# Routed experts as three fp32r products of leading parts and rests, with the tokens stationary and the weights streaming

## The chip, the cores and the metric

The kernel runs on one core of one Trainium2 chip. The metric is device microseconds (us) of one execution, the median of the runs shown. Engine names: PE is TensorE, PEld its weight loads, DVE is VectorE, ACT is ScalarE, POOL is GpSimd, and SPq is the queue in which SyncE issues its DMAs.

## What is computed

One layer of an encoder trunk over 512 tokens of width 1024, all float32: an attention sub-layer (a combined projection, two attention branches, gates, an output projection, a gated residual add), then a mixture of experts, then a last RMSNorm. The part that matters here is the second half:

```python
h = modulate(rms_norm(x, norm2_g[layer]), sh2, sc2)
idx, w = route(hf, w_router, router_bias)          # 8 of 64 experts for each token
# for each block of up to 128 tokens of one expert e:
(silu(xb @ w_exp_gate[e]) * (xb @ w_exp_up[e])) @ w_exp_down[e]   # 1024 -> 256 -> 1024
x = x + g2 * (routed * w + shared)                 # shared: one more such expert for all tokens
return rms_norm(x, final_norm_g)
```

An expert's weights are three matrices of 1 MB each. 64 experts and the overflow blocks (an expert with more than 128 tokens gets a second block) make 67 passes in this run.

## The kernel before

**The first half.** PE computes the projections, gates, branches and the output projection as three fp32r products each (`three`, L1417: leading part by leading part, leading part by rest, rest by leading part). ACT copies a unit of weights (128x2048) into fp32r, which is its leading part (`hi_weights`, L620), and POOL subtracts that from the unit to get the rest (`lo_weights`, L506).

**The step between.** After the output projection `norm2` (L1133) scales the rows on DVE, PE transposes them, and DVE and ACT apply scale `a2` and shift while they empty PSUM (`turned2`, L1142, and L756). POOL writes the scaled rows to DRAM (L532). Router logits, the top-k on DVE (L1173 to L1236), the rank products on PE (`ranks`, L1680), and the shared expert (`shared_tile`, L1670; its down product L1801 with ACT emptying at L808, and four stores into the DRAM sum at L425) lead to the experts.

**The experts, one pass e at a time.** All engines run their own program and meet at semaphores:

- SP loads gate, up and down of an expert into a ring of four experts in SBUF (`load_gate_up` L396, `load_down` L401). Gate and up of e+4 are loaded once the gate and up products of e are done, down of e+4 once the down product of e is done. A row of the gate load is 1 KB long, of the down load 4 KB (`expert_unit`, L357).
- POOL gathers the rows of expert e+5 (`gather`, L541) and then adds the output rows of e to the sum in DRAM (`add_rows`, L552). An add waits for the add before it (`added`), as both may touch one row.
- PE, in `pe_pass` (L1775): token numbers of e+5 (`tokens`, L1703), gate and up of e+1 (`gate_up`, L1728: weights stationary, the 128 tokens moving, fp32), the eight transposes of e+2 (`turn_tokens`, L1721), down of e (`down`, L1741: activations stationary, 512 columns of weights moving, fp32).
- DVE, in `dve_pass` (L1335): token numbers and weights (`indices`, L1267), the product of silu and up (L1295), half of the transposed tokens with scale and shift (`turn_x`, L1284), the next one-hot matrix (`one_hot`, L1261), and in the first five passes a part of the list of overflow blocks (`overflow_list`, L1297).
- ACT, in `act_pass` (L792): silu, the other half of the transposed tokens, and the two halves of the output times the routing weight (`weigh`, L786) into one of four buffers.

After 64 experts an overflow loop runs the remaining blocks; SP loads each of them when the down product before is done (L454). At the end SP waits for the last add, loads the sum (L461), and DVE and ACT form the residual and the final norm from `x_sb`, which has stayed in SBUF since the output projection.

Of the kernel before, what the change touches and what calls it, by code (L numbers as in the profile page):

```python
# [103 lines left out]
def build(nc, x_d, c_d, pos_d, n1_d, n2_d, w_ada_d, b_ada_d, w_in_d, b_in_d, lam_d, dag_d, sinks_d,  # L104
# [28 lines left out]
    sum_d = nc.dram_tensor("ffn_sum", (S, D), F32, kind="Internal").ap()  # L133

    with ExitStack() as ctx:
# [15 lines left out]
        split = same_space(*[(f"w_{'hi' if s % 2 else 'lo'}{s // 2}", UNIT) for s in range(12)])  # L151
        wring = sb("wring", 12 * UNIT)
# [6 lines left out]
        G = sb("G", 16 * S)  # L159
        O = sb("O", 8 * S)  # L160
        xg = sb("xg", 2 * D)[:, :].rearrange("p (b d) -> p b d", b=2)
        gate_b = sb("gate_b", D)
        gate2_b = sb("gate2_b", D)
        fng = gate_b
        bias_v = sb("bias_v", 640)
        wr = sb("wr", KD * N_EXP)[:, :].rearrange("p (k e) -> p k e", k=KD)

        hsT = [bias_v[:, 0:S], wr.rearrange("p k e -> p (k e)")]
        hact = sb("hact", 2 * KF * SLOTS)[:, :].rearrange("p (b k s) -> p b k s", b=2, k=KF)
# [32 lines left out]
        mixed = O[:, 0:2 * S].rearrange("p (b s) -> p b s", b=2)  # L202
        junk2 = O[:, 2 * S:4 * S]
        sg = [O[:, 2 * S:3 * S], O[:, 5 * S:6 * S]]
        sh_rows = hT.rearrange("p k s -> p (k s)").rearrange("p (t d) -> p t d", t=TT)
# [11 lines left out]
        logits_T = rt(4, 2 * TE)  # L217
        top8 = O[:, 3 * S:3 * S + TE]
# [24 lines left out]
        cact, a1, a2 = col(8), col(8), col(8)  # L243
# [16 lines left out]
        T_BANK, O_BANK, IDX_BANK, RANK_BANK = 6, 7, 6, 7  # L260
# [33 lines left out]
        xgT_done, xgT_dve, xgT_act = sem("xgT_done"), sem("xgT_dve"), sem("xgT_act")  # L294
        gu_done, dn_done = sem("gu_done"), sem("dn_done")
        silu_ready, hact_ready = sem("silu_ready"), sem("hact_ready")
        y_ready = sem("y_ready")
# [3 lines left out]

        ov_landed = [sem(f"ov_landed{q}") for q in range(6)]
        sd_done, sd_rows, sd_stored = sem("sd_done"), sem("sd_rows"), sem("sd_stored")
# [48 lines left out]
        RINGS = N_EXP // DEPTH  # L352
        OVER_PASSES = (MAX_OVER + DEPTH) // DEPTH

        total = wring[:, 0:TT * D].rearrange("p (t d) -> p t d", t=TT)
# [10 lines left out]
        def _(sp):  # L366
# [21 lines left out]

            sp.wait_ge(tile_done, tile_no["branch", 15] + 1)
# [3 lines left out]
            def load_shared(q, w, k):  # L393
                sp.dma_start(as_k(q, k), w.rearrange("(k p) n -> p k n", p=P)).then_inc(landed[q], 16)
# [13 lines left out]
            load_down(2, 2)  # L408
            sp.wait_ge(tile_done, tile_no["out", 2 * TT - 1] + 1)
            load_shared(10, w_su_d, KD)  # L410
            for j in (0, 1):
# [8 lines left out]
            load_gate_up(3, 3)  # L420
            sp.wait_ge(sd_done, 2 * TT)
            load_down(3, 3)
            for t in range(TT):
                sp.wait_ge(sd_rows, 2 * t + 2)
                sp.dma_start(sum_d[t * P:(t + 1) * P, :], sh_rows[:, t, :]).then_inc(sd_stored, 16)  # L425
# [22 lines left out]
            with sp.Fori(0, OVER_PASSES) as ii:  # L448
                with sp.If(DEPTH * ii < n_over):
                    for u in range(DEPTH):  # L450
                        i = DEPTH * ii + u
                        with sp.If(i < n_over):
                            e = sp.value_load(over_i[0:1, bass.ds(i, 1)], min_val=0, max_val=N_EXP - 1)
                            sp.wait_ge(dn_done, N_EXP - 1 + i)  # L454
                            for q, (w, k) in enumerate(((w_eg_d, KD), (w_eu_d, KD), (w_ed_d, KF))):
                                sp.dma_start(as_k(3 + 3 * (u % 2) + q, k),
                                             expert_unit(w, e)).then_inc(ov_landed[3 * (u % 2) + q], 16)

# [1408 lines left out]
```

## Time and profile before

| | us |
|---|---|
| median of 3 runs (1345.19 to 1346.88) | 1346.26 |
| the profiled execution, its own time | 1345.34 |
| its span, first to last instruction | 1343.5 |
| PE busy in the span | 1233.8 (92%) |
| DVE / ACT / POOL busy | 497.8 / 426.8 / 313.0 |

The chain that ended last lies on PE for 84% of the span: 36% on L1737 (gate and up) and 17% on L1747 (down). HBM was read for 309 MB and written for 41 MB. In the 40 slices of the page the DMA engines show 9 tenths from the 18th slice on, which is the expert stage, and PE 9 tenths as well.

In the rows, a timeline row gives the start in us, the length in us, engine, line, operation, output<-input, a count, and in brackets the idle time before it with its releaser. A row of a window gives its two ends and length, then for PE, PEld, DVE, ACT and POOL the busy us with the number of instructions, then the granted clock of PE (1.00 is full speed, 2.4 GHz), the DMA engines' busy share, and GB/s. A row on a DMA issue ends with the median us from issue to landing. A row of a group gives the count, then the busy time in us and the mean length of one in ns, then idle time before.

### The profile page before, as it was taken

What the parts mean: (1) busy time and instruction counts of PE and PEld (TensorE: products, weight loads), DVE (VectorE), ACT (ScalarE), POOL (GpSimd) and SP (SyncE); (2) the same over time, 40 slices, a digit from 0 to 9 for tenths busy, and PEclk for the clock granted to TensorE, in tenths of its full rate; (3) what the DMA queues carried; (4) which work ended last, traced back from release to release, by engine and by line L of the source; (5) the groups of instructions that cost most, each with busy time, mean ns of one, the idle gap of its engine ahead of it and who ended that gap; (6) DMA issues with size and microseconds to landing.
All of it is one profiled execution on the core that took longest, in us unless ns stands there. A gap on an engine that the chain in (4) does not pass through costs nothing.

```text
span 1343.5 us, 20644 instructions
## 1 busy us (share of the span) xinstructions
PE 1233.8 (92%) x7825; PEld 1005.7 (75%) x7826; DVE 497.8 (37%) x1207; ACT 426.8 (32%) x887; POOL 313.0 (23%) x200
## 2 busy tenths in 40 slices
PE   3789979889899999999999999999999999999891
PEld 3669866668688756888888888888888888887680
DVE  6723379877653361332222122222222222221114
ACT  2464624444531212222222222222222222222212
POOL 1343311212382010221222222212222222211210
PEclk9899999989999999999999999999999999999996
DMA  9333244335425276999999999999999998999663
GB/s 303 117 113 95 63 157 157 126 115 168 144 107 203 80 256 227 301 300 311 309 300 310 317 311 313 308 303 303 300 295 304 294 307 286 300 315 326 202 200 127
DMA packets 229607, 314.93 MB, mean 234 GB/s; under 512 B 15811, under 2 KB 197166, under 8 KB 229550
## 3 DMA queue, kind: packets, MB, share of 16 engines
q1 hardware_dynamic: 208829, 275.85, 61.0%
q0 software_dynamic: 20720, 38.31, 11.3%
q8 instruction: 37, 0.61, 0.2%
q14 instruction: 21, 0.16, 0.0%
HBM read 309.36 MB, written 41.42 MB: 261 GB/s over the span
## 4 chain that ended last, share of the span: by engine, by line
PE 84%; DVE 7%; DMA 4%; ACT 2%; SPq 2%; issue 1%; ACTq 0%; POOLq 0%; DVEq 0%
PE psum L1737 36%; PE psum L1747 17%; PE psum L1419 7%; PE psum L1421 6%; PE psum L1420 6%; PE psum L1725 4%; PE psum L1679 2%; DVE sums_onehot L904 2%; SPq L387 1%; DMA wring<-in_w_ada_dram 1%; PE psum L1801 1%; DMA wring<-in_w_in_dram 1%; DVE wring L1018 1%; DMA wring<-in_w_exp_up_dram 1%; PE psum L1512 1%
## 5 line engine op out<-in xcount | busy, mean ns | idle before, releaser
L1737 PE MATMUL psum<-G,wring 128*128 128x128 f32 x4288 | 497.1, 277 | 4.3 <-DMA wring<-in_w_exp_up_dram 1.7
L1737 PEld LDWEIGHTS psum<-G,wring 128*128 128x128 f32 x4288 | 486.7, 193 | 7.6 <-issue 7.6
L1747 PE MATMUL psum<-wring,hact 128*128 128x512 f32 x536 | 241.5, 593 | 3.0 <-DVE hact L1295 1.6
L1295 DVE TENSOR_TENSOR hact<-hact,psum 128x256 f32<-128x256 f32 x67 | 28.2, 421 | 498.6 <-ACT hact L783 498.6
L510 POOL TENSOR_TENSOR w_lo<-wring,w_hi 128x2048 fp32r<-128x2048 f32 x25 | 115.5, 4625 | 272.0 <-ACT w_hi L626 272.0
L1747 PEld LDWEIGHTS psum<-wring,hact 128*128 128x128 f32 x536 | 96.6, 190 | 99.9 <-issue 99.9
L783 ACT ACTIVATE hact<-psum 128x256 f32<-128x256 f32 x67 | 25.8, 385 | 408.2 <-PE psum L1737 408.2
L1419 PE MATMUL psum<-h_hi,w_hi 128*128 128x512 f32 x296 | 125.4, 424 | 24.2 <-DVE h_lo L956 7.3
L557 POOL DMA_INDIRECT ffn_sum<-G,idx_i x34 | 53.8, 1584 | 305.1 <-ACT G L790 286.7
L1421 PE MATMUL psum<-h_hi,w_lo 128*128 128x512 f32 x296 | 121.0, 409 | 0.0
L1420 PE MATMUL psum<-h_lo,w_hi 128*128 128x512 f32 x296 | 120.6, 407 | 0.0
L557 POOL DMA_INDIRECT ffn_sum<-xg,idx_i x33 | 52.3, 1583 | 289.4 <-ACT xg L790 281.3
L777 ACT ACTIVATE G<-psum,mod,small 128x128 f32<-128x128 f32 x268 | 100.7, 456 | 43.7 <-PE psum L1725 43.7
L1288 DVE TENSOR_SCALAR G<-psum,small,mod 128x128 f32<-128x128 f32 x268 | 91.6, 404 | 29.2 <-PE psum L1725 26.4
L1419 PEld LDWEIGHTS psum<-h_hi,w_hi 128*128 128x128 f32 x296 | 59.8, 202 | 38.8 <-issue 16.0
L547 POOL DMA_INDIRECT G<-xn_scratch,idx_i x67 | 69.4, 1036 | 77.9 <-DVE idx_i L1273 27.3
L1725 PE MATMUL psum<-ident,G 128*128 128x128 f32 x536 | 69.5, 273 | 0.0
L1421 PEld LDWEIGHTS psum<-h_hi,w_lo 128*128 128x128 f32 x296 | 58.6, 198 | 13.4
L1420 PEld LDWEIGHTS psum<-h_lo,w_hi 128*128 128x128 f32 x296 | 59.5, 201 | 11.8
L1725 PEld LDWEIGHTS psum<-ident,G 128*128 128x128 f32 x536 | 60.8, 141 | 1.1 <-issue 1.1
L626 ACT ACTIVATE w_hi<-wring 128x2048 fp32r<-128x2048 f32 x25 | 47.7, 1908 | 34.1 <-DMA wring<-in_w_in_dram 30.4
L904 DVE SCALAR_TENSOR_TENSOR sums_onehot<-wring,small,sums_onehot 128x256 f32<-128x256 f32 x132 | 58.3, 510 | 0.0
(244 smaller groups left out, 1225.6 us busy)
## 6 DMA issues: line engine op xcount, KB each, us to landing
wring<-in_w_exp_gate_dram SPq DMA_DIRECT2D x67, 1024.0 KB, 12.0
wring<-in_w_exp_up_dram SPq DMA_DIRECT2D x67, 1024.0 KB, 16.7
wring<-in_w_exp_down_dram SPq DMA_DIRECT2D x67, 1024.0 KB, 15.0
wring<-in_w_ada_dram SPq DMA_DIRECT2D x24, 1024.0 KB, 6.7
wring<-in_w_in_dram SPq DMA_DIRECT2D x9, 1024.0 KB, 5.7
wring<-in_w_gate_dram SPq DMA_DIRECT2D x8, 1024.0 KB, 5.6
x_sb<-in_x_dram SPq DMA_DIRECT2D x8, 512.0 KB, 8.1
wring<-in_w_out_dram SPq DMA_DIRECT2D x4, 1024.0 KB, 7.1
```

Source lines behind the costliest of these rows:

```text
L510: pool.tensor_tensor(split[q][:, :], slot(q), split[hi][:, :].bitcast(F32), ALU.subtract).then_inc(w_lo_ready, 1)
L547: pool.indirect_dma_start(out=x_exp[:, j % DEPTH, :], out_offset=None, in_=xn2_d[:, :], in_offset=bass.IndirectOffsetOnAxis(ap=idx_i[:, j: ...
L557: pool.indirect_dma_start(out=sum_d[:, :], out_offset=bass.IndirectOffsetOnAxis(ap=idx_i[:, j:j + 1], axis=0), in_=y_bufs[j % DEPTH], in_o ...
L777: ins = act.activation(xgT[:, b, k, :], bank(4, 2)[:, k * P:(k + 1) * P], ACT.Identity, bias=mod[:, 3 * KD + k:3 * KD + k + 1], scale=a2[: ...
L904: step(dve.scalar_tensor_tensor(out=acc, in0=w[:, k, :], scalar=cact[:, k:k + 1], in1=acc, op0=ALU.mult, op1=ALU.add))
L1288: ins = dve.tensor_scalar(xgT[:, b, k, :], bank(4, 2)[:, k * P:(k + 1) * P], a2[:, k:k + 1], mod[:, 3 * KD + k:3 * KD + k + 1], ALU.mult, ...
L1419: pe.matmul(out, lhs[0], rhs[0], start=first, stop=False)
L1420: pe.matmul(out, lhs[0], rhs[1], start=False, stop=False)
L1421: return pe.matmul(out, lhs[1], rhs[0], start=False, stop=last)
L1725: mm = pe.transpose(bank(4, 2)[:, k * P:(k + 1) * P], x[:, k * P:(k + 1) * P], ident[:, :])
L1737: mm = pe.matmul(bank(2 + b)[:, o:o + SLOTS], w[:, k, m * P:(m + 1) * P], xgT[:, b, k, :], start=(k == 0), stop=(k == KD - 1))
L1747: mm = pe.matmul(bank(half), hact[:, b, k, :], w[:, k, half * S:(half + 1) * S], start=(k == 0), stop=(k == KF - 1))
```

## The change

The three products of an expert become `three` fp32r products as in the first half. Tokens are the stationary operand of gate and up, and 512 weight columns (256 of gate, 256 of up) are the moving one, so the result has tokens on partitions and is transposed again by PE (two transposes) before the down product. The leading parts of the weights are made by ACT (three copies of 128x2048 for each expert, into the places of `h_hi`, `h_lo`, `O` and `xg`), the rests by DVE (gate and up) and POOL (down), in place in the ring. Leading parts of tokens and activations come from ACT, their rests from DVE. The routing weight is applied with silu times up on DVE. Scale and shift of the second norm are applied to the rows before the transposes; for that they pass through DRAM and come back as broadcast rows. As `x_sb` lies in the place of `h_hi`, the residual is stored to DRAM and comes back at the end into the ring. The weight loads take eight (gate, up) or two (down) consecutive rows for a partition, 8 KB in one piece. There are two output buffers in place of four. The overflow list is made in one go before the first expert, and overflow blocks use the ring of four.

```diff
+        xgT_hi, xgT_lo = [m_hi[:, 4 * n:4 * n + 4, :]...]
+        y_bufs = [gate_b[:, :], gate2_b[:, :]]
+        hi_sets = [[h_hi[...] for n in range(2)] + [xg_r[:, :]],
+                   [h_lo[...] for n in range(2)] + [O_r[:, 2 * S:6 * S]]]
...
-            return src[bass.ds(e, 1)].rearrange("a (k p) f -> p (a k) f", p=P)
+            return src[bass.ds(e, 1)].rearrange("a (p k) f -> p (a k) f", p=P)
...
+            sp.wait_ge(mod2_rows, 1)
+            sp.dma_start(mod2_d.rearrange("a (k p) -> (a k) p", p=P), rows[0:16, :]).then_inc(mod2_out, 16)
+            sp.wait_ge(mod2_out, 16)
+            sp.wait_ge(yT_done, 8)
+            for dst, part in ((shift2_b, 0), (scale2_b, 1)):
+                sp.dma_start(dst, mod2_d[part, :].partition_broadcast(P)).then_inc(mod2_in, 16)
...
+            for t in range(TT):
+                sp.wait_ge(sd_rows, 2 * t + 2)
+                sp.dma_start(sum_d[t * P:(t + 1) * P, :], y_bufs[t % 2]).then_inc(sd_stored[t % 2], 16)
...
-                            sp.wait_ge(dn_done, N_EXP - 1 + i)
+                            sp.wait_ge(dn_done, N_EXP - DEPTH + 1 + i)
...
+            sp.wait_ge(dn_done, n_over + N_EXP)
+            sp.wait_ge(gate2_out, 16)
+            sp.dma_start(gate2_back, gate2_d[0, :].partition_broadcast(P)).then_inc(gate2_in, 16)
+            for t in range(TT):
+                sp.wait_ge(x2_out, 16 * TT)
+                sp.dma_start(x2_back[:, t, :], x2_d[t * P:(t + 1) * P, :]).then_inc(x2_in, 16)
+            sp.dma_start(fng, fng_d.partition_broadcast(P)).then_inc(fng_in, 16)
...
+            def lo_down(e, j):
+                pool.wait_ge(dn_hi_ready, e + 1)
+                lo_of(3 * (j % DEPTH) + 2, hi_sets[j % 2][2]).then_inc(dn_lo_ready, 1)
+            for c in range(2):
+                pool.wait_ge(gu_hi_ready, c + 1)
+                lo_of(c, hi_sets[0][c]).then_inc(first_lo, 1)
...
                     gather(e + AHEAD, (j + AHEAD) % UNROLL)
+                    lo_down(e + 1, j + 1)
                     add_rows(e, j)
...
+            act.wait_ge(x2_out, 16 * TT)
+            hi_gate_up_of(0, 1, 0)
...
             def act_pass(i, last=False):
                 for j in range(UNROLL):
                     e = UNROLL * i + j
+                        past(act, added, 16 * (e - 2))
+                        empty_y(e - 1, y_bufs[(j - 1) % 2])
+                    turn_act(e)
+                        hi_gate_up_of(e + 2, round_of(i, j + 2), j + 2)
+                        hi_down_of(e + 1, round_of(i, j + 1), j + 1)
                         silu(e + 1, (j + 1) % 2)
+                        x_hi(e + 2, j % 2)
...
+                if n >= 4 and n % 2 == 0:
+                    act.wait_ge(sd_stored[n // 2 % 2], 16)
...
-                normed(t, rs2)
+                step(dve.scalar_tensor_tensor(out=scaled, in0=x_sb[:, t, :], scalar=rs2[:, t:t + 1], in1=scale2_b,
+                                              op0=ALU.mult, op1=ALU.mult))
+                settle()
+                dve.tensor_tensor(xg[:, t % 2, :].rearrange("p (k q) -> p q k", k=KD),
+                                  scaled.rearrange("p (q k) -> p q k", k=KD),
+                                  shift2_b.rearrange("p (q k) -> p q k", k=KD), ALU.add).then_inc(xn_ready, 1)
...
+            def lo_gate_up(e, j):
+                for c in range(2):
+                    q = 3 * (j % DEPTH) + c
+                    dve.wait_ge(gu_hi_ready, 2 * e + c + 1)
+                    dve.tensor_tensor(raw_r(q), slot(q), hi_sets[j % 2][c].bitcast(F32),
+                                      ALU.subtract).then_inc(gu_lo_ready, 1)
...
                         indices(e + AHEAD, (j + AHEAD) % UNROLL)
+                    act_lo(e)
                     if not last or j + AHEAD + 1 < UNROLL:
                         one_hot(e + AHEAD + 1, (j + AHEAD + 1) % 2)
+                        lo_gate_up(e + 2, j + 2)
+                        gate_up(e + 1, m % 2, idx_w[:, m:m + 1])
+                        x_lo(e + 2, j % 2)
...
+                for k in range(KD):
+                    mm = three(bank(2 + b).rearrange("p (c f) -> p c f", c=2), [x[:, b, k, :] for x in (xgT_hi, xgT_lo)],
+                               [w[:, k, :, :] for w in (hi_gate_up[b], lo)], k == 0, k == KD - 1)
...
             def down(e, b, q):
+                pe.wait_ge(actT_lo_ready, e + 1)
+                pe.wait_ge(dn_lo_ready, e + 1)
                 past(pe, y_ready, e)
...
+                    turn_act(e)
                     if not last or j + 1 < UNROLL:
+                        gate_up_expert(e + 1, j + 1)
```

## Rows read from the trace of the kernel before

**Rows 1.** Windows of the expert stage; of one add late in it.

```profile
544.00:1232.00 688.00, 686.97 (x4953) 568.53 (x4952) 165.07 (x473) 186.04 (x414) 153.66 (x117) 1.00 0.95 306
...
1266.76:1276.96 10.20, 6.05 (x27) 3.95 (x26) 2.12 (x5) 2.66 (x6) 2.65 (x2) 0.83 1.04 349
```

**Rows 2.** Timeline of one expert pass, PE alone.

```profile
911.11 1.04 PE L1725 MATMUL psum<-ident,G 128*128 128x128 f32 x8
911.99 3.60 PE L1747 MATMUL psum<-wring,hact 128*128 128x512 f32 x8
...
915.42 0.24 PE L1711 MATMUL psum<-O,sums_onehot 128*128 x4
...
915.52 7.39 PE L1737 MATMUL psum<-G,wring 128*128 128x128 f32 x64
...
922.75 1.04 PE L1725 MATMUL psum<-ident,G 128*128 128x128 f32 x8
```

**Rows 3.** Timeline of PE in the output projection (three fp32r products, 512 columns).

```profile
458.92 0.39 PE L1419 MATMUL psum<-w_hi,m_hi 128*128 128x512 f32 x1
...
463.45 0.39 PE L1421 MATMUL psum<-w_hi,m_lo 128*128 128x512 f32 x1
```

**Rows 4.** Groups by line and shape, on ACT, POOL and DVE.

```profile
L626 ACT ACTIVATE w_hi<-wring 128x2048 fp32r<-128x2048 f32 x25 | 47.7, 1908 | 34.1 <-DMA wring<-in_w_in_dram 30.4 <-DMA wring<-in_w_gate_dram 1.9 <-DMA wring<-in_w_out_dram 1.5
L733 ACT ACTIVATE h_hi<-psum 128x512 fp32r<-128x512 f32 x4 | 2.0, 602 | 0.0
L510 POOL TENSOR_TENSOR w_lo<-wring,w_hi 128x2048 fp32r<-128x2048 f32 x25 | 115.5, 4625 | 272.0 <-ACT w_hi L626 272.0
L1311 DVE TENSOR_TENSOR O<-O,iota_s 128x2048 f32<-128x2048 f32 x1 | 2.3, 2284 | 0.0
L1265 DVE TENSOR_TENSOR sums_onehot<-iota_s,O 128x512 bf16<-128x512 f32 x64 | 43.5, 681 | 0.0
L1402 DVE TENSOR_TENSOR x_sb<-x_sb,wring 128x1024 f32<-128x1024 f32 x4 | 4.9, 1225 | 0.1
```

**Rows 5.** Timeline of POOL and DVE where POOL makes rests.

```profile
353.19 4.59 POOL L510 TENSOR_TENSOR w_lo<-wring,w_hi 128x2048 fp32r<-128x2048 f32 x1 [18.11 <-ACT w_hi L626]
362.19 4.54 POOL L510 TENSOR_TENSOR w_lo<-wring,w_hi 128x2048 fp32r<-128x2048 f32 x1 [4.41 <-ACT w_hi L626]
...
355.06 4.87 DVE L1101 TENSOR_TENSOR O<-O,small 128x2048 f32<-128x2048 f32 x1
...
362.63 2.48 DVE L1113 TENSOR_TENSOR h_lo<-psum,h_hi 128x512 fp32r<-128x512 f32 x4 [1.07 <-ACT h_hi L733]
```

**Rows 6.** The adds into the DRAM sum: median landing, then timeline of the last ones.

```profile
ffn_sum<-xg,idx_i POOLq DMA_INDIRECT x5, 9.1
...
1266.76 1.59 POOL L557 DMA_INDIRECT ffn_sum<-xg,idx_i  x1 [7.84 <-ACT xg L790]
...
1277.12 0.16 DVE L1272 TENSOR_REDUCE idx_w<-psum 128x1 f32<-128x3 f32 x1 [4.18 <-DMA ffn_sum<-xg,idx_i]
...
1277.82 1.58 POOL L557 DMA_INDIRECT ffn_sum<-xg,idx_i  x1 [8.10 <-DMA ffn_sum<-xg,idx_i]
```

**Rows 7.** DMA totals of three windows: 482 to 490, 474 to 482, 900 to 1000.

```profile
DMA packets 2267, 2.93 MB, mean 366 GB/s; under 512 B 42, under 2 KB 2056, under 8 KB 2267
...
DMA packets 1201, 3.24 MB, mean 405 GB/s; under 512 B 70, under 2 KB 529, under 8 KB 1199
...
DMA packets 21701, 29.99 MB, mean 300 GB/s; under 512 B 1803, under 2 KB 18574, under 8 KB 21701
```

**Rows 8.** Timeline between the output projection and the experts.

```profile
479.40 0.21 DVE L1181 TENSOR_TENSOR over_f<-O 128x32 f32<-128x32 f32 x1
...
486.51 0.59 PE L1688 MATMUL psum<-O,upper 128*128 128x256 f32 x2
```

**Rows 9.** Timeline at the end: down of expert 63 and of the last block.

```profile
1266.14 3.67 PE L1747 MATMUL psum<-wring,hact 128*128 128x512 f32 x8 [1.42 <-ACT xg L790]
...
1310.17 3.69 PE L1747 MATMUL psum<-wring,hact 128*128 128x512 f32 x8 [1.11 <-DVE hact L1295]
```

More of the change, by code:

```diff
@@ L408, in _, with keep_x2 @@
             load_down(2, 2)
+            def keep_x2(t):
+                sp.wait_ge(x2_ready, t + 1)
+                sp.dma_start(x2_d[t * P:(t + 1) * P, :], x_sb[:, t, :]).then_inc(x2_out, 16)
+            for t in range(TT - 1):
+                keep_x2(t)
             sp.wait_ge(tile_done, tile_no["out", 2 * TT - 1] + 1)
             load_shared(10, w_su_d, KD)
+            keep_x2(TT - 1)
             for j in (0, 1):
@@ L569, in pool_pass @@
                     gather(e + AHEAD, (j + AHEAD) % UNROLL)
+                    lo_down(e + 1, j + 1)
                     add_rows(e, j)
-            pool.wait_ge(sd_stored, 16 * TT)
+            for b in range(2):
+                pool.wait_ge(sd_stored[b], 16 * TT // 2)
             pool_pass(0)
@@ L729, in _ @@
             hi_weights("branch_b", 0)
+            act.wait_ge(mod2_T, 1)
+            act.activation(rows[0:16, :], bank(T_BANK)[0:16, 0:P], ACT.Copy).then_inc(mod2_rows, 1)
             for n in range(8):
@@ L765, in _, with hi_one, hi_gate_up_of, hi_down_of @@
             act.activation(scores, bank(5)[:, 0:TE], ACT.Sigmoid).then_inc(scores_ready, 1)
+            def hi_one(landings, j, c):
+                q = 3 * (j % DEPTH) + c
+                act.wait_ge(landed[q], 16 * (landings + dense_uses[q]))
+                act.activation(hi_sets[j % 2][c], slot(q), ACT.Copy).then_inc(dn_hi_ready if c == 2 else gu_hi_ready, 1)
+            def hi_gate_up_of(e, landings, j):
+                past(act, gu_done, e - 1)
+                for c in range(2):
+                    hi_one(landings, j, c)
+            def hi_down_of(e, landings, j):
+                past(act, dn_done, e - 1)
+                hi_one(landings, j, 2)
+            act.wait_ge(x2_out, 16 * TT)
+            hi_gate_up_of(0, 1, 0)
+            for b in range(2):
+                act.wait_ge(xn2_stored[b], 32)
+            hi_down_of(0, 1, 0)
             for k in range(2):
@@ L1104, in _ @@
             dve.wait_ge(free_d, sum(1 for t in tiles[:tile_no["ada", 23] + 1] if t[2] == "D"))
+            dve.sem_inc(gate2_ready, 1)
             dve.tensor_scalar(gate_b[:, :], gate_b[:, :], 0.5, None, ALU.mult)
-            dve.scalar_tensor_tensor(out=a2, in0=part(4), scalar=1.0, in1=cols[:, ROW_N2:ROW_N2 + 8],
-                                     op0=ALU.add, op1=ALU.mult)
+            dve.scalar_tensor_tensor(out=part(4), in0=part(4), scalar=1.0, in1=cols[:, ROW_N2:ROW_N2 + 8],
+                                     op0=ALU.add, op1=ALU.mult).then_inc(mod2_ready, 1)
             for n in range(8):
@@ L1153, in _ @@
                     dve.wait_ge(tile_done, n + 1)
+                    if t and half == 0:
+                        dve.wait_ge(xn_ready, TT + t)
                     step(dve.tensor_tensor(mixed[:, half, :], bank(n % 2), gate_b[:, half * S:(half + 1) * S], ALU.mult))
@@ L1741, in down, with turn_act @@
+                mm.then_inc(gu_done, 1)
+            def turn_act(e):
+                pe.wait_ge(hact_ready, e + 1)
+                by_row = act_rows.rearrange("p (f k) -> p k f", k=KF)
+                for k in range(KF):
+                    mm = pe.transpose(bank(ACT_BANK)[:, k * P:(k + 1) * P], by_row[:, k, :], ident[:, :])
+                mm.then_inc(actT_done, 1)
             def down(e, b, q):
-                pe.wait_ge(hact_ready, e + 1)
+                pe.wait_ge(actT_lo_ready, e + 1)
+                pe.wait_ge(dn_lo_ready, e + 1)
@@ L1743, in down @@
                 past(pe, y_ready, e)
-                w = as_k(q, KF)
+                w = [part.rearrange("p (k f) -> p k f", k=KF) for part in (hi_sets[b][2], raw_r(q))]
                 for half in range(2):
                     for k in range(KF):
-                        mm = pe.matmul(bank(half), hact[:, b, k, :], w[:, k, half * S:(half + 1) * S],
-                                       start=(k == 0), stop=(k == KF - 1))
+                        mm = three(bank(half), [a[:, k, :] for a in (actT_hi, actT_lo)],
+                                   [part[:, k, half * S:(half + 1) * S] for part in w], k == 0, k == KF - 1)
@@ L1749, in down @@
                 mm.then_inc(dn_done, 1)
-            dense_uses = [fills(len(units), s) + int(s in (9, 10, 11)) for s in range(12)]
-            def round_of(i, j):
-                return UNROLL // DEPTH * i + j // DEPTH + 1
-            def arrived(i, j, part):
-                q = 3 * (j % DEPTH) + part
-                pe.wait_ge(landed[q], 16 * (round_of(i, j) + dense_uses[q]))
             def turn_expert(e, i, j):
```

264 lines of the change are left out of this document (152 added, 112 removed).

## The prediction

> **What bounds the kernel now.** I read the page's chain of waits first: PE carries 84% of it, 53% on the two lines of the expert products. Then the windows: from 544 to 1232 us PE is busy 686.97 of 688 us at full clock, beside a DMA share of 0.95 at 306 GB/s [rows 1]. The timeline shows why: eight transposes at 911.11, the down product from 911.99, the token numbers at 915.42, gate and up from 915.52, and the next transposes at 922.75 [rows 2]. One pass takes 922.75 - 911.11 = 11.64 us, without a gap. PE is the bound, with DMA close under it: if PE gets faster, the question is which of the others ends last.
>
> **What PE does after.** In the output projection the starts of 21 fp32r matmuls of 512 columns span 463.45 - 458.92 = 4.53 us, 0.227 us from one to the next [rows 3]. Gate and up become 8 x 3 = 24 of these, 5.4 us, for 7.23 (922.75 - 915.52). Down becomes 12, 2.7 us, for 3.43 (915.42 - 911.99) [rows 2]. The eight transposes keep 0.88 and the token numbers 0.1. Two transposes of the activations add 0.22, and changes between fp32 and fp32r some 0.3, an estimate. PE's own pass is 5.4 + 2.7 + 0.88 + 0.1 + 0.22 + 0.3 = 9.6 us.
>
> **What the other engines do after, in each pass.** ACT: three leading parts at 1.9, four PSUM copies of 512 columns at 0.5 to 0.6, silu and transposed activations at about 0.4 each (a quarter of a 2048-column copy plus its fixed part): 5.7 + 2.2 + 0.8 = 8.7 us [rows 4]. It fits, with 0.9 to spare.
>
> DVE makes two rests of 128x2048 from SBUF, 2.28 each, and the one-hot matrix, 0.68; POOL makes one rest, 4.6 [rows 4]. These meet. POOL's subtraction ran from 353.19 to 357.78; DVE's 2048-column product issued at 355.06 took 4.87 us, not 2.28, and ended 2.15 after POOL's end: it did nothing until POOL was done. From 362.63 four subtractions whose other input is in PSUM ran at 0.62 each beside POOL's next one [rows 5]. So DVE instructions with two SBUF inputs queue with POOL's rests, and this queue is 2 x 2.28 + 0.68 + 4.6 = 9.85 us a pass. In order: DVE's gate and up rests, POOL's down rest, the one-hot matrix, the next rests. Behind the blocked one-hot matrix wait DVE's rests, then silu times up, then the tokens' rests, for which PE's next gate and up waits; about half a microsecond of slack hides the difference from 9.6. By the Trainium skill (SBUF — State Buffer, Who interferes with whom) such a DVE instruction also holds POOL off until it ends. By it the 9.85 stands; were only DVE ever held off, POOL could run under DVE's rests and the pass would fall to 9.6. The rows show only DVE waiting.
>
> **The add into DRAM.** An add waits for the one before it. It lands 9.1 us (median) after issue [rows 6]. The add issued at 1266.76 came in a window of 349 GB/s [rows 1], its waiter on DVE starts at 1277.12, so it took some 10.2, and the next one starts at 1277.82, so 0.85 comes on top [rows 6]. At 11.64 a pass this chain is hidden; after, it is 9.1 + 0.85 = 9.95 at today's load and 10.2 + 0.85 = 11.05 at the other. The load rises: 306 GB/s x 11.64 = 3.56 MB a pass, in 10.3 us 346 GB/s. Against that, loads in 8 KB pieces should make the engines more efficient: windows that are nearly all 1 KB pieces moved 366 GB/s, one with mostly larger ones 405 [rows 7]. At 405 the bytes alone take 8.8 us. I take 9.45 for the landing, between 9.1 and 10.2, so 10.3 us a pass. What is late next is then `y_ready` and POOL's down rest behind the add; both have over 1 us.
>
> **Outside the steady passes.** The loop passes are 62 that shorten by 11.64 - 10.3 = 1.34: -83. Down of 63 to down of the last block takes 44.0 us now [rows 9]. An overflow block after has no overlap between its gate and up and the next block's rests: 5.4, then silu, product, transposes and copy 1.7, two leading parts 3.8, the last rest 2.3, tokens' rests 1.2: 14.4, three times 43.2: -1. Its loads come earlier, which is what keeps it from costing more.
>
> Before the experts: the first rests (`first_lo`) are two POOL subtractions of 4.6, made possible right when DVE starts the top-k. Its tensor_tensor instructions from 479.40 on have two SBUF inputs, and PE takes up the ranks at 486.51 as soon as they are chosen [rows 8]. Of 9.2 us of POOL I take 7.5 as delay. The second norm costs two DVE instructions of 1.2 [rows 4] in place of one, +1 after the last tile, less on the copies; the mod2 transpose +1. The shared expert's rows now wait for stores in two buffers; gate and up of expert 0 are 1.9 shorter: -1.5 together, between -4 and +8. Sum +8. The other x2 stores and broadcast loads go where DMA has room: nothing, and if not, at most their 2 to 3 MB at 405 GB/s.
>
> At the end 3 MB (residual, gate, norm weights) are loaded from the last down product on, beside the last add. Between nothing and 7.5 us (3 MB at 405 GB/s); I take 3.
>
> Sum against the profiled execution's 1345.3: -83 - 1 + 8 + 3 = 1272.3; the median of the runs is 0.9 above that execution: 1273.
>
> **The rivals.**
> **A. The add chain hides.** Larger pieces leave the queues shorter and adds land in under 9 us; the pass is the 9.85 of the queue between DVE and POOL. For it: 5% spare DMA share even now. Against it: PE's demand rises by 18%. 62 x 1.79 = 111: 1245.
> **B. The add lands at the loaded 10.2.** Pass 11.05, 62 x 0.59 = 37: 1319. For it: the only add seen at such a rate. Against it: that window had 1 KB pieces.
> **C. Slower: the add waits behind large pieces.** An add is 128 rows on 16 engines, 8 each. If each of its rows waits for one weight piece, a piece of 8 KB instead of 1 KB costs 7168 B / (366 / 16 GB/s) = 0.31 us more, 8 times 2.5 us. Landing 9.0 + 2.5 = 11.5, pass 12.35, 62 x 0.71 = +44: 1400. It decides from a landing of 10.7 on, where the pass passes 11.54 and the +10 of the rest is no longer earned. Against it: down pieces are 4 KB already. The Trainium skill (DMA: Bandwidth & Descriptors, Queues, rings and completion order) says that an engine alternates between its queues at the end of a packet of several pieces; by it the turn would change little, and this rival would shrink.
> **D. No change:** gains eaten by the start, the end and B together, 1343 to 1349.
> That fp32r would not run at 0.227 here I exclude: same operand widths, and 256-column halves change only an address.
>
> **How the numbers follow.** Forecast 0.47, A 0.20, B 0.17, C 0.12, D 0.04. The forecast's own range is 1255 to 1300 (pass 10.1 to 10.7). The range 1240 to 1335 takes in A and B with the bounds of start and end, leaves out C and D. A measurement of this kernel can tell about 0.2% from no change (three runs lie within 1.7 us). Faster by over that: forecast, A, B = 0.84. Within: 0.03. Slower: C and the worse part of D, 0.13.
>
> **What would show it.** Pass length between two down products: 10.3, with PE idle ahead of gate and up. POOL's adds released by DMA, not by ACT, and landings of 9.3 to 9.6. DVE's one-hot instructions at 2 to 3 us instead of 0.68 where POOL's subtraction runs. Top-k instructions of DVE at up to 4.6, ranks about 8 us later. PE's granted clock near 1.00, unless its waits grow. It is wrong if ACT is busy all the pass (its copies longer than 1.9), if the adds are again released by ACT and the pass is 9.9 (A), or if they land in over 10.7 (C).

## The result, and the profile after

The kernel after takes 1383.61 us (median of 4 runs, 1374.24 to 1387.18), the kernel before 1346.32 us beside it: ratio 1.028, 95% interval 1.0252 to 1.0309. It is slower, where the prediction said 1273 us. The profiled execution is the slowest of the four, 1387.18 us; its span is 1385.4 us, against 1343.5 us before: 41.9 us more.

The page of the kernel after first: busy times, the chain of waits by engine and by line, three groups of instructions, and two of the three loads of the expert weights with their time from issue to landing.

```profile
PE 1172.2 (85%) x5548; PEld 932.5 (67%) x5549; DVE 1068.5 (77%) x1264; ACT 763.0 (55%) x1010; POOL 700.9 (51%) x268
...
DMA 50%; PE 26%; DVE 12%; issue 5%; ACT 2%; SPq 2%; POOL 1%; POOLq 1%; ACTq 0%; DVEq 0%
DMA ffn_sum<-gate_b,idx_i 47%; PE psum L1560 7%; PE psum L1561 7%; PE psum L1562 7%; DVE sums_onehot L1014 2%; PE psum L1824 1%; SPq L414 1%; DMA wring<-in_w_ada_dram 1%; DMA G<-xn_scratch,idx_i 1%; DMA wring<-in_w_in_dram 1%; DVE wring L1128 1%; DVE att_s L1100 1%; PE psum L1784 1%; POOL ring_r L611 1%; DVE att_s L1098 1%
...
L605 POOL DMA_INDIRECT ffn_sum<-gate_b,idx_i x67 | 170.3, 2542 | 234.6 <-DMA ffn_sum<-gate_b,idx_i 157.8
...
L1415 DVE TENSOR_TENSOR ring_r<-wring,h_hi 128x2048 fp32r<-128x2048 f32 x66 | 212.5, 3259 | 12.9 <-ACT h_hi L836 12.9
...
L1383 DVE TENSOR_TENSOR sums_onehot<-iota_s,O 128x512 bf16<-128x512 f32 x64 | 159.5, 2493 | 0.0
...
wring<-in_w_exp_gate_dram SPq DMA_DIRECT2D x67, 1024.0 KB, 6.2
...
wring<-in_w_exp_down_dram SPq DMA_DIRECT2D x67, 1024.0 KB, 10.4
```

Before, PE carried 84% of this chain. Now one transfer carries 47% of it: the add of an expert's rows into the sum in DRAM. POOL spends 2542 ns on issuing one, where it was 1.59 us [rows 6]. DVE's one-hot matrix takes 2493 ns for 681 [rows 4], its rests 3259 for 2284. The weights themselves are early: they land 6.2 to 10.4 us after their issue, where it was 12.0 to 16.7 before.

Next the adds alone, the first 56 of them, up to where the pass stays steady: duration of the issue (ns, min/median/max), what ended POOL's idle time ahead of them, and their time to landing.

```profile
L605 POOL DMA_INDIRECT ffn_sum<-gate_b,idx_i x56: 1599/2630/3685, 559.8 to 1221.3; - x56
...
  DMA ffn_sum<-gate_b,idx_i: 142.9, 43
...
DMA to landing us min/median/max: 7.0/11.2/12.7
```

Of 56 adds 43 waited for the landing of the one before, which takes 11.2 us in the median, 9.1 before [rows 6]. From one landing to the next issue there are 0.8 us, nearly always the same. The pass from add to add is 12.03 us in the mean, 11.64 before [rows 2].

The windows of the expert stage (columns as in rows 1), and its last stretch with the overflow blocks:

```profile
700.00:900.00 200.00, 177.24 (x841) 141.76 (x840) 189.64 (x152) 137.28 (x152) 140.20 (x51) 0.93 0.86 306
900.00:1100.00 200.00, 176.96 (x832) 141.84 (x830) 190.13 (x147) 135.99 (x149) 137.83 (x49) 0.92 0.85 303
...
1240.00:1385.00 145.00, 88.74 (x375) 69.79 (x373) 75.89 (x69) 64.65 (x81) 64.81 (x23) 0.79 0.50 169
```

PE is busy 177.24 of 200 us at a granted clock of 0.93, where it was full and at 1.00 [rows 1]; DMA has room (0.86). DVE looks full with 189.64 of 200, but much of that is waiting, as the timeline shows: POOL above, DVE below (start, duration, engine, line; in brackets the idle time before).

```profile
784.04 3.69 POOL L605 DMA_INDIRECT ffn_sum<-gate_b,idx_i  x1 [2.15 <-DMA ffn_sum<-gate_b,idx_i]
...
789.10 4.63 POOL L611 TENSOR_TENSOR ring_r<-wring,O_r 128x2048 fp32r<-128x2048 f32 x1
796.73 3.43 POOL L605 DMA_INDIRECT ffn_sum<-gate_b,idx_i  x1 [3.01 <-DMA ffn_sum<-gate_b,idx_i]
...
777.62 8.63 DVE L1415 TENSOR_TENSOR ring_r<-wring,h_hi 128x2048 fp32r<-128x2048 f32 x2 [0.49 <-ACT h_hi L836]
...
788.76 5.51 DVE L1383 TENSOR_TENSOR sums_onehot<-iota_s,O 128x512 bf16<-128x512 f32 x1
794.20 4.48 DVE L1415 TENSOR_TENSOR ring_r<-wring,h_lo 128x2048 fp32r<-128x2048 f32 x2
```

Two things are to be seen. The one-hot matrix of 788.76 starts before POOL's rest of 789.10 and still ends only at 794.27, after POOL's end at 793.73. And it goes the other way round as well: the add of 784.04 ends its issue at 787.73, 1.48 us after the end of DVE's two rests at 786.25 (777.62 + 8.63); the add of 796.73 ends at 800.16, 1.48 us after the rest that ended at 798.68. From 700 to 1100 us all 33 adds started under such a DVE rest, and each ended its issue 1.47 to 1.50 us after it. So POOL's issue of an indirect transfer seems to be held up by DVE's instruction with two SBUF inputs; two runs below, where the rests are out of the way, put the issue back at 1.6 us.

**Where the 41.9 us lie**, by the issue times of the adds. The first add went from 545.21 to 559.83 us: +14.6. From it to that of expert 63 the time went from 732.6 (1277.82 - 545.21) to 745.5 us (1305.34 - 559.83): +12.9. From there to the last add, three overflow blocks, from 38.3 to 49.2: +11. From the last add to the end from 27.4 to 30.8: +3.4.

### The profile page after: what moved, and what is told of

It reads as the page before. It is cut to its first block, busy times and chain, and to the rows that moved or that the text cites. A ratio compares the mean times of both kernels' runs of the same rounds, so it can differ in the third digit from the quotient of the medians.

```text
span 1385.4 us, 16524 instructions
## 1 busy us (share of the span) xinstructions
PE 1172.2 (85%) x5548; PEld 932.5 (67%) x5549; DVE 1068.5 (77%) x1264; ACT 763.0 (55%) x1010; POOL 700.9 (51%) x268
## 3 DMA queue, kind: packets, MB, share of 16 engines
q0 software_dynamic: 20576, 37.78, 10.9%
## 4 chain that ended last, share of the span: by engine, by line
DMA 50%; PE 26%; DVE 12%; issue 5%; ACT 2%; SPq 2%; POOL 1%; POOLq 1%; ACTq 0%; DVEq 0%
DMA ffn_sum<-gate_b,idx_i 47%; PE psum L1560 7%; PE psum L1561 7%; PE psum L1562 7%; DVE sums_onehot L1014 2%; PE psum L1824 1%; SPq L414 1%; DMA wring<-in_w_ada_dram 1%; DMA G<-xn_scratch,idx_i 1%; DMA wring<-in_w_in_dram 1%; DVE wring L1128 1%; DVE att_s L1100 1%; PE psum L1784 1%; POOL ring_r L611 1%; DVE att_s L1098 1%
## 5 line engine op out<-in xcount | busy, mean ns | idle before, releaser
L605 POOL DMA_INDIRECT ffn_sum<-gate_b,idx_i x67 | 170.3, 2542 | 234.6 <-DMA ffn_sum<-gate_b,idx_i 157.8
L1561 PE MATMUL psum<-ring_r,m_hi 128*128 128x512 f32 x536 | 229.5, 428 | 0.0
L1415 DVE TENSOR_TENSOR ring_r<-wring,h_hi 128x2048 fp32r<-128x2048 f32 x66 | 212.5, 3259 | 12.9 <-ACT h_hi L836 12.9
L1415 DVE TENSOR_TENSOR ring_r<-wring,h_lo 128x2048 fp32r<-128x2048 f32 x66 | 204.9, 3143 | 10.1 <-ACT h_lo L836 10.1
L611 POOL TENSOR_TENSOR ring_r<-wring,xg_r 128x2048 fp32r<-128x2048 f32 x34 | 159.7, 4698 | 3.9 <-ACT xg_r L836 3.2
L1383 DVE TENSOR_TENSOR sums_onehot<-iota_s,O 128x512 bf16<-128x512 f32 x64 | 159.5, 2493 | 0.0
L611 POOL TENSOR_TENSOR ring_r<-wring,O_r 128x2048 fp32r<-128x2048 f32 x33 | 155.6, 4715 | 5.6 <-ACT O_r L836 4.8
L1560 PE MATMUL psum<-h_hi,m_hi 128*128 128x512 f32 x272 | 120.2, 442 | 19.7 <-DVE m_hi L1407 19.6
L1560 PE MATMUL psum<-h_lo,m_hi 128*128 128x512 f32 x264 | 118.9, 450 | 18.4 <-DVE m_hi L1407 18.4
L836 ACT ACTIVATE h_hi<-wring 128x2048 fp32r<-128x2048 f32 x68 | 126.3, 1913 | 0.0
L1562 PE MATMUL psum<-h_hi,m_hi 128*128 128x512 f32 x272 | 115.0, 423 | 0.0
L1562 PE MATMUL psum<-h_lo,m_hi 128*128 128x512 f32 x264 | 113.3, 429 | 0.0
## 6 DMA issues: line engine op xcount, KB each, us to landing
wring<-in_w_exp_down_dram SPq DMA_DIRECT2D x67, 1024.0 KB, 10.4
```

What stands on the lines that cost most here:

```text
L605: pool.indirect_dma_start(out=sum_d[:, :], out_offset=bass.IndirectOffsetOnAxis(ap=idx_i[:, j:j + 1], axis=0), in_=y_bufs[j % 2], in_offse ...
L611: return pool.tensor_tensor(raw_r(q), slot(q), hi.bitcast(F32), ALU.subtract)
L836: act.activation(hi_sets[j % 2][c], slot(q), ACT.Copy).then_inc(dn_hi_ready if c == 2 else gu_hi_ready, 1)
L1383: dve.tensor_tensor(onehot[:, b, :, :], slots4, column(e), ALU.is_equal).then_inc(oh_ready, 1)
L1415: dve.tensor_tensor(raw_r(q), slot(q), hi_sets[j % 2][c].bitcast(F32), ALU.subtract).then_inc(gu_lo_ready, 1)
L1560: pe.matmul(out, lhs[0], rhs[0], start=first, stop=False)
```

## The experiments

The questions: what made the landing longer, from 8.85 to 11.15 us in the mean of the steady adds, and is it the chain of adds at all that sets the time? Landing is counted from the start of the issue. The **pieces theory** is the prediction's rival C: an add's rows wait behind weight pieces of 8 KB. The **issue theory** came with the trace after: the issue stands under DVE's rests. The **engine rival** says that PE at its lower clock, or the splits (the instructions that make the rests, on DVE and POOL), which exclude each other, set the pass, and the adds only end together with it.

**Small pieces.** Only the view of the expert loads goes back:

```diff
-            return src[bass.ds(e, 1)].rearrange("a (p k) f -> p (a k) f", p=P)
+            return src[bass.ds(e, 1)].rearrange("a (k p) f -> p (a k) f", p=P)
```

> Only the view of the expert loads goes back to that of before: gate and up in pieces of 1 KB, down in pieces of 4 KB (the rows of the weights then lie in another order than the tokens', so the routed output is another one; the work is the same). Pieces theory (the add's rows wait behind the 8 KB pieces of the weight loads): the add lands in 9 to 9.5 us again, the pass falls to 10.3 to 10.6 us, about 1290 us. Issue theory (the add lands late since its descriptors are written late, under DVE's and POOL's splits): landing stays at 11.1 us, time 1384 us within 1%, with the DMA busy share going up.

Measured: 1378.97 us, ratio 1.0249 (1.0232 to 1.0266). Adds and windows:

```profile
L605 POOL DMA_INDIRECT ffn_sum<-gate_b,idx_i x54: 1599/1863/3700, 567.1 to 1191.8; - x54
...
  DMA ffn_sum<-gate_b,idx_i: 23.1, 11
...
DMA to landing us min/median/max: 7.7/9.3/11.8
```

```profile
700.00:900.00 200.00, 175.86 (x829) 140.56 (x828) 154.44 (x153) 136.17 (x152) 145.05 (x52) 0.93 0.95 303
```

Only 11 of 54 adds still wait for the one before: the landing came down to 9.3 us (mean 9.42) though DMA is busier, 0.95 for 0.86. So the pieces do lengthen it. Taken from the end of the issue, it is 9.42 - 2.05 = 7.4 us here, 8.85 - 1.59 = 7.3 before and 11.15 - 2.63 = 8.5 after: 1.1 to 1.2 us for the pieces, and the other 1.0 is the issue's. But the time did not follow. The pass is 11.8 us, at 303 GB/s and a DMA share of 0.95, and down weights took 16.1 us to land for 10.4: most likely the transfers now set it, which the runs with two sums below bear out. Of the pieces theory's expectation the landing was right and the pass was not. The issue theory's time, within 1% of 1384 us, came true by luck, as the landing on which it stood did not stay at 11.1 us.

**Two sums.** Odd experts add into a sum of their own, so that an add waits only for the one two experts before:

```diff
+    odd_d = nc.dram_tensor("odd_sum", (S, D), F32, kind="Internal").ap()
+    sums = (sum_d, odd_d)
...
-                past(pool, added, 16 * e)
+                past(pool, added[j % 2], 16 * before)
...
-                    out=sum_d[:, :], out_offset=...
+                    out=sums[j % 2][:, :], out_offset=...
...
+                dve.tensor_tensor(total[:, t, :], total[:, t, :], total_odd[:, t, :], ALU.add).then_inc(sum_step, 1)
```

> Odd experts add into a second sum in DRAM (zeroed during the attention, added to the first at the end), so an add waits only for the add of two experts before. Chain theory (the serial chain of adds, landing 11.1 us plus 0.8 us, sets the pass of 12.05 us): the pass falls to the next limit, the splits' queue and PE at about 10.8 us, so 62 x 1.25 = 78 us off, and the blocks of the overflow lose some more: about 1295 us, between 1270 and 1320. Rival (PE's lower clock and the splits set the pass, and the adds only end together with it): within 1% of 1384 us.

Measured: 1331.93 us, ratio 0.9913 (0.9885 to 0.9941). The engine rival falls: 52 us went, though every engine does the work of before in the experts, and the kernel is now 0.9% faster than the one before. In the profiles the stretch from the first add to that of expert 63 fell from 745.5 to 687.3 us. The second sum has a price at the end, where it is loaded and added: from the last add to the end 38.5 us for 30.8. The granted clock came up with the shorter waits, from 0.92 to 0.97 (900 to 1100 us), so the lower clock was what the waits did, not their cause. The expected 1295 was not reached, and the time lies outside its range, 1270 to 1320. Windows of the first five passes, of the whole stage and of a late stretch, then the chain of waits:

```profile
565.57:613.32 47.75, 47.75 (x252) 39.27 (x251) 40.79 (x46) 40.08 (x46) 43.23 (x15) 1.00 0.99 349
560.00:1210.00 650.00, 594.93 (x2963) 479.29 (x2963) 523.77 (x530) 484.44 (x538) 473.03 (x176) 0.98 0.92 329
900.00:1100.00 200.00, 180.50 (x885) 144.59 (x884) 159.69 (x162) 145.15 (x161) 138.36 (x53) 0.97 0.91 326
```

```profile
PE 42%; DMA 34%; DVE 13%; issue 4%; ACT 4%; SPq 2%; POOL 0%; ACTq 0%; DVEq 0%; POOLq 0%
DMA wring<-in_w_exp_down_dram 30%; PE psum L1580 12%; PE psum L1581 11%; PE psum L1582 11%; PE psum L1889 2%; DVE m_hi L1425 2%; PE psum L1844 2%; SPq L417 1%; DVE sums_onehot L1032 1%; DMA wring<-in_w_in_dram 1%; DMA wring<-in_w_ada_dram 1%; DVE wring L1146 1%; DMA G<-xn_scratch,idx_i 1%; ACT w_hi L709 1%; PE psum L1673 1%
...
wring<-in_w_exp_gate_dram SPq DMA_DIRECT2D x67, 1024.0 KB, 27.1
...
wring<-in_w_exp_down_dram SPq DMA_DIRECT2D x67, 1024.0 KB, 30.7
```

The first five passes take 47.75 / 5 = 9.55 us with PE busy without a gap at a clock of 1.00: this is PE's own pass, predicted as 9.6. They live on units loaded ahead. DMA is at 0.99 and 349 GB/s in them and cannot keep up: later the pass is longer (10.93 us in the mean up to 1210), and a load lands 27 to 31 us after its issue. The chain of waits runs over the down weights, 30% of it.

**Without POOL's down rest**, one sum. POOL writes 8 columns of the rest, and PE takes the leading parts twice in place of the rests:

```diff
-                lo_of(3 * (j % DEPTH) + 2, hi_sets[j % 2][2]).then_inc(dn_lo_ready, 1)
+                lo_of(3 * (j % DEPTH) + 2, hi_sets[j % 2][2], 8).then_inc(dn_lo_ready, 1)
```

> POOL writes the rest of 8 of the 2048 columns of each down weight (the others are left out; PE multiplies the leading parts of down twice in their place, with as many products). Chain theory: the add's landing stays near 11 us, since DVE's splits and the weight pieces are as before; the time moves by less than 2%, 1360 to 1384 us, though DVE's 4.6 us of waiting under POOL in each pass go. Rival (the splits on the shared port set the pass): pass 10 to 10.5 us, about 1285 us.

Measured: 1331.59 us, ratio 0.9905 (0.9878 to 0.9932), between the two. The adds:

```profile
L605 POOL DMA_INDIRECT ffn_sum<-gate_b,idx_i x58: 1592/1602/2687, 566.1 to 1196.6; - x58
...
DMA to landing us min/median/max: 8.8/10.2/11.7
```

My expectation was wrong in its "stays near 11 us": the issue is back at 1.6 us, though DVE's rests are all there. They are no longer pushed back by POOL and are done before the add's turn (in one pass they end at 805.23 and the add is issued at 809.27 us). The landing fell by just that, to a mean of 10.14 (8.5 behind the issue, as after), and the pass to 11.01. The chain is still there: the add has 47% of the chain of waits, and 10.14 + 0.8 gives 10.9. The transfers ask for as much, as the same edit with two sums below was no faster (1334.98 us). So this run does not speak for the splits' queue.

**Without DVE's rests**, one sum (the same edit on `lo_gate_up`, 8 columns, and PE takes the leading parts of gate and up twice):

> DVE writes the rests of 8 of the 2048 columns of each gate and up weight (the others are left out; PE multiplies the leading parts twice in their place; POOL's down rest stays). Issue theory (the add lands late since DVE's splits hold up the writing of its descriptors): the issue goes back from 2.6 us to about 1.6 us and the landing by 1 us or more, to 9.5 to 10 us: pass 10.6 us, about 1300 us. Pieces theory (after the run with small pieces, whose adds landed in 9.3 us): the issue shortens, the landing falls by no more than that 1 us to 10.1 us or stays at 11, pass 11 to 12 us, 1320 to 1384 us.

Measured: 1339.11 us, ratio 0.9958 (0.9941 to 0.9974).

```profile
L605 POOL DMA_INDIRECT ffn_sum<-gate_b,idx_i x57: 1584/1602/2014, 561.8 to 1189.3; - x57
...
DMA to landing us min/median/max: 7.0/10.5/11.2
```

The issue is shorter by 1.0 us, the landing by 0.8 (mean 10.33, 8.7 behind the issue), the pass is 11.2 us. That is what the pieces theory, with the issue's share added, gives, and 10.33 + 0.8 is the pass within 0.1. The page is less clear here than the arithmetic: its chain of waits lies on PE for 71% and on the add for 5%. Both theories hold, each for about half of the 2.3 us.

**Late first rests.** POOL's two rests of expert 0 go behind the fourth gather:

```diff
             for e in range(AHEAD):
+                if e == AHEAD - 1:
+                    for c in range(2):
+                        pool.wait_ge(gu_hi_ready, c + 1)
+                        lo_of(c, hi_sets[0][c]).then_inc(first_lo, 1)
                 gather(e, e)
```

> POOL's rests of expert 0's gate and up move from the top-k to behind the fourth gather. If DVE's top-k stood under them, its two operations of 3.7 and 4.7 us take 0.2 and 0.4 us again, the ranks come 7.7 us earlier, and the whole time falls by 7 to 8 us, to 1376 us; if expert 0's products then wait for the rests, less than 4 us.

The kernel after had this in its timeline, POOL's rests and DVE's two instructions of the top-k:

```profile
483.39 9.00 POOL L611 TENSOR_TENSOR ring_r<-wring,h_hi 128x2048 fp32r<-128x2048 f32 x2 [8.97 <-ACT h_hi L836]
...
484.30 3.69 DVE L1299 TENSOR_TENSOR over_f<-O 128x32 f32<-128x32 f32 x1
488.02 4.65 DVE L1307 TENSOR_TENSOR O<-over_f 128x256 f32<-128x256 f32 x1
```

and the late rests leave of it

```profile
483.80 0.22 DVE L1300 TENSOR_TENSOR over_f<-O 128x32 f32<-128x32 f32 x1
484.05 0.42 DVE L1308 TENSOR_TENSOR O<-over_f 128x256 f32<-128x256 f32 x1
```

Measured: 1374.59 us, ratio 1.023 (1.0203 to 1.0256) for 1.028; the first add is at 552.98 us, 6.9 earlier. It is 9 us less where 7 to 8 were expected, and DVE's two instructions are short again, as expected.

**Both repairs together**, two sums and late first rests.

> The two sums of the second experiment and POOL's late rests of expert 0 together, everything computed. If the two are independent, 1332 less 7 to 9 us, 1324 us (1318 to 1330), against 1344 us of the kernel before: ratio 0.985.

Measured: 1323.53 us, ratio 0.9826 (0.9794 to 0.9858), as expected. This is the version to keep: 23 us faster than the kernel before, 60 than the kernel after. The first add is at 549.87 us, 10 us ahead of the kernel after.

**Two sums with small pieces**, and **two sums without POOL's down rest**, to see what holds the pass at 10.93:

> Two sums, with the expert loads in pieces of 1 KB and 4 KB again (tokens and weights in different orders, so the routed output is another one; the work is the same). Transfer theory (with the chain of adds gone the DMA engines set the pass, busy 0.93, weights landing 27 to 31 us after their issue): the small pieces make the pass about as long as with one sum, 11.5 to 11.8 us, 1365 to 1375 us. Rival (PE and the splits set the pass of 10.9 us): 1332 us within 1%.

> Two sums, and POOL writes the rest of 8 of 2048 columns of each down weight (the others left out, PE's products as many). Transfer theory: pass 10.9 us as with the two sums alone, 1320 to 1332 us. Rival (the queue of splits on the shared port sets the pass of 10.9 us): 4.7 us of the queue gone, pass about 10 us, 1275 us.

Measured: 1383.66 us, ratio 1.0277 (1.0235 to 1.032), pass 11.80; and 1334.98 us, ratio 0.9924 (0.99 to 0.9949), pass 10.94. The windows of the first and the second:

```profile
700.00:900.00 200.00, 175.61 (x833) 140.35 (x831) 147.75 (x149) 136.79 (x151) 145.04 (x50) 0.93 0.96 303
```

```profile
700.00:900.00 200.00, 179.87 (x887) 144.83 (x886) 134.91 (x158) 145.53 (x160) 80.45 (x54) 0.97 0.93 333
```

With the adds free, the size of the pieces alone decides over 52 us, and 4.7 us of POOL in each pass over none. Both times are a little above the forecast of the transfer theory, 1365 to 1375 and 1320 to 1332 us, and far from the rivals'. The splits' queue does not set the steady pass of 10.9 us.

**Two products of three**, one sum: the tokens' rests times the leading parts of the weights are left out, so PE has a third less to do in the experts.

```diff
+            def two(out, lhs, rhs, first, last):
+
+                pe.matmul(out, lhs[0], rhs[0], start=first, stop=False)
+                return pe.matmul(out, lhs[0], rhs[1], start=False, stop=last)
...
-                    mm = three(bank(2 + b)...
+                    mm = two(bank(2 + b)...
```

> The kernel after with two products of three in the experts (the tokens' rests times the leading parts of the weights are left out): PE's work falls by a third, some 3.6 us of each pass. Chain theory (the adds, landing 11.1 us plus 0.8 us, set the pass): within 1% of 1384 us, a few us off in prologue and overflow blocks. Rival (PE at its granted clock of 0.92 sets the pass): down to the next limit, 1290 us or less.

Measured: 1361.63 us, ratio 1.012 (1.0085 to 1.0155), 22 us off where the chain theory gave up to 14.

```profile
L605 POOL DMA_INDIRECT ffn_sum<-gate_b,idx_i x55: 1599/2618/3667, 564.9 to 1196.1; - x55
...
  DMA ffn_sum<-gate_b,idx_i: 148.1, 49
...
DMA to landing us min/median/max: 9.4/10.8/12.4
```

Nearly all adds wait for the one before. The pass is 11.66 us, 0.37 shorter, as the landing is (mean 10.81); the overflow blocks, which wait for PE, gave 9 us. A third of PE's work was worth 0.37 of 12 us.

**No down weights behind expert 3**, with two sums and with one, both without POOL's down rest. The experts behind use the four down units that are there:

```diff
-                    sp.wait_ge(dn_done, e - DEPTH + 1)
-                    load_down(e, j)
```

> Two sums, POOL's down rest left out, and no down weights loaded after expert 3 (the experts behind it and the overflow use the four down units that are there): a third of the weight bytes gone, every product and all else as before. Transfer theory (bytes set the pass of 10.9 us with two sums): the pass falls to PE's, 9.6 us, as in the first passes of the two-sum kernel, time 1335 less 62 x 1.3, about 1255 us. Rival (some engine sets it): 1335 us within 1%.

> One sum, POOL's down rest left out, and no down weights loaded after expert 3. The run without POOL's rest had the add at issue 1.6 us, landing 10.1 us, pass 11.0 us. If the add's rows wait behind the weights' pieces, with a third of these gone the landing falls to 8 to 9.3 us, the pass to the larger of that plus 0.8 us and PE's 9.6: about 9.8 us, 1255 to 1270 us. If the landing does not depend on how much the weights load, it stays at 10.1 and the time at 1332 us within 1%.

Measured: 1241.8 us, ratio 0.925 (0.9221 to 0.9279), and 1237.41 us, ratio 0.9207 (0.9184 to 0.923). Windows of the first, adds of the second:

```profile
700.00:900.00 200.00, 200.00 (x1050) 164.43 (x1049) 154.97 (x190) 167.88 (x190) 86.86 (x43) 1.00 0.84 277
```

```profile
L603 POOL DMA_INDIRECT ffn_sum<-gate_b,idx_i x65: 1552/1924/3550, 563.9 to 1187.7; - x65
...
  ACT gate_b L880: 316.9, 57
...
DMA to landing us min/median/max: 4.5/7.0/9.4
```

With a third of the weights' bytes gone both run at PE's 9.5 us a pass, PE busy 200 of 200 us at a clock of 1.00. Both are faster than forecast, 1255 us and 1255 to 1270. The landing fell to 7.0 us (8 to 9.3 were expected), so that even the single chain (7.1 + 0.8 = 7.9) is hidden: most of its adds are released by ACT. An add's landing follows the weight loads beside it, by the size of their pieces and by their bytes. That its rows stand behind them in a queue is the likely way, but no row here looks into the queues.

## Why the prediction was wrong

**The bound before: right, but half seen.** PE was full. DMA at 0.95 beside it [rows 1] was called close under it; it was a limit of its own. With 1 KB and 4 KB pieces the bytes of the kernel after take 11.8 us a pass (the runs with small pieces, 303 GB/s), about as long as PE's 11.64. The 366 and 405 GB/s of rows 7 came from stretches of 8 us without adds, and the expert stage did not hold them: with 8 KB pieces and two sums it moved 349 in the first five passes and 329 from 560 to 1210 us.

**PE after: right.** 9.6 predicted, 9.55 measured in the first five passes with two sums, 9.5 in the runs without down weights. The 0.3 us in the sum for changes between fp32 and fp32r is an estimate that no run takes apart. The prediction's "clock near 1.00, unless its waits grow" went the second way, 0.93.

**The splits' queue: seen rightly, sized a little high, and read on one side only.** One-hot at 2493 ns and DVE behind POOL are as predicted. In the first passes with two sums the queue can be seen full:

```profile
569.62 5.33 POOL L629 TENSOR_TENSOR ring_r<-wring,O_r 128x2048 fp32r<-128x2048 f32 x1 [0.44 <-ACT O_r L854]
...
565.97 4.49 DVE L1433 TENSOR_TENSOR ring_r<-wring,h_hi 128x2048 fp32r<-128x2048 f32 x2
...
574.11 1.39 DVE L1401 TENSOR_TENSOR sums_onehot<-iota_s,O 128x512 bf16<-128x512 f32 x1
575.56 4.50 DVE L1433 TENSOR_TENSOR ring_r<-wring,h_lo 128x2048 fp32r<-128x2048 f32 x2
```

DVE's rests end at 570.46 us, POOL's rest at 574.95, the one-hot matrix at 575.50, and the next rests start at 575.56. The queue thus takes 9.59 us in this pass, 0.3 less than predicted, and it fills the pass of 9.55 just as PE does. Which of the two would end last there, these passes cannot tell; at 10.9 us and more the queue does not bind.

What the prediction set aside was the other direction. It took from the Trainium skill (SBUF — State Buffer, Who interferes with whom) that such a DVE instruction also holds POOL off until it ends. The trace agrees in two places: POOL's rest of 569.62, started under DVE's, took 5.33 us for 4.63, and the issue of an add ended 1.47 to 1.50 us after DVE's rest, 33 of 33 times. It does not in a third: 17 times in the kernel after, DVE's one-hot matrix started 0.2 to 0.5 us before POOL's rest, as at 788.76, and POOL's rest still took its 4.6 us while the matrix waited; no run shows why. The cost of this direction was not in the queue. It was in the issue of the add, 1.05 us in the chain, which no term of the sum had. The Trainium skill (SBUF — State Buffer, SBUF: two separate sides) tells of such a stall for VectorE's two-port operations: GpSimd writes the descriptors of its own transfers and cannot while VectorE holds the shared ports, so that the transfer looks blocked. For `tensor_tensor` the Trainium skill (SBUF — State Buffer, Who interferes with whom) reports no stall of a DMA. DVE's rests are such instructions, and here they held up the issue of the indirect add; the measurement decides.

**The add into DRAM: this is the step that failed.** "I take 9.45 for the landing, between 9.1 and 10.2, so 10.3 us a pass." It is 11.15 in the mean, 12.03 a pass. The mechanism was the right one, with the chain and its 0.85 us (0.8 measured); the landing was mis-sized by 1.7 us. Against the kernel before (8.85 in the mean) it grew by 2.3: 1.05 of issue, which was not counted, and 1.2 for the pieces, which the prediction had let help; it had allowed 0.35 over the median in all. Rival C named the pieces with 2.5 us and came out at 1400; they cost half of that, 0.15 us for each of 8 rows. That its time is only 13 us off is in part luck, as the issue filled up what the pieces did not cost. The trace stands beyond its turning point, "from a landing of 10.7 on". The argument against it, that down pieces are 4 KB already, counted one load in three. By the Trainium skill (DMA: Bandwidth & Descriptors, Queues, rings and completion order) an engine changes queues only at the end of a packet of several pieces, and the prediction let the rival shrink by it. The measurement decides: small pieces brought 1.1 us back. In time the step is nearly the whole miss: -83 was predicted from the first add to that of expert 63, +12.9 came, 96 of 115 us.

**Even without the chain 10.3 was out of reach.** What is late next was given as `y_ready` and POOL's rest. With two sums it was the weights, 10.93 us a pass, with POOL's rest or without it.

**Overflow blocks: -1 predicted, +11 measured.** The blocks took 14.7, 18.1 and 16.5 us for 14.4. The timeline of PE in the second of them, with early and late matmuls of the gate and up product, and a window of the early ones:

```profile
1319.39 0.79 PE L1560 MATMUL psum<-h_lo,m_hi 128*128 128x512 f32 x1 [3.42 <-DVE m_hi L1407]
1319.98 0.63 PE L1561 MATMUL psum<-ring_r,m_hi 128*128 128x512 f32 x1
1320.41 0.63 PE L1562 MATMUL psum<-h_lo,m_hi 128*128 128x512 f32 x1
...
1325.94 0.40 PE L1561 MATMUL psum<-ring_r,m_hi 128*128 128x512 f32 x1
1326.17 0.39 PE L1562 MATMUL psum<-h_lo,m_hi 128*128 128x512 f32 x1
...
1319.40:1325.00 5.60, 5.60 (x13) 4.44 (x14) 0.00 (x0) 0.00 (x0) 4.97 (x2) 0.50 0.04 5
```

The matmuls start 0.43 us apart at first, at a granted clock of 0.50, the lower level of TensorE's clock (1.2 GHz), and 0.23 apart at the end. PE had idled 3.42 us ahead of the first. The product took 8.4 us (1327.77 - 1319.39), not 5.4: 3.0 of the 3.7 us by which this block is over. In the stretch from 1240 us the granted clock is 0.79.

**The start: +8 predicted, +14.6 measured.** DVE's two instructions under POOL's rests cost 7.7 us (3.69 + 4.65, where they take 0.21 [rows 8] and 0.42) where 7.5 was said. Ahead of them the top-k begins 4.9 us later (481.54 for 476.63 us), behind the second norm and the turned shift, which were counted with 2; behind them, in the shared expert and expert 0, 2.0 more were lost where 1.5 were to be won; that is inside the bounds of -4 and +8. **The end: +3 predicted, +3.4 measured.**

## What to carry to other kernels

A chain of dependent transfers has a period of its own, and it must be priced at the load that the change makes, issue time included. When an engine gets faster, look for the serial resource that was hidden under it, and cut its dependence (here a second sum, 52 us) before the engine's work. And if GpSimd issues transfers, look at what VectorE runs then: here instructions with two SBUF inputs lengthened the issue from 1.59 to 2.63 us.

## What was not expected of the hardware

- POOL's issue of an indirect transfer ended 1.47 to 1.50 us after the end of a DVE rest that ran at its start, in 33 of 33 cases; alone it takes 1.6 us.
- Weight loads in 8 KB pieces need less time of the DMA engines (share 0.86 for 0.95 at nearly the same rate, 306 and 303 GB/s), yet let an add land later: 8.5 us after the end of its issue for 7.4.
- With a third of the weights' bytes gone, one sum, the add landed 5.2 us after the end of its issue (7.13 - 1.91) for 8.5.
